# Attention exponentials issued one unit ahead, x loaded and squared in four pieces, eight gates spilled without their sigmoid

**Trace summary.** How to read it: one execution, slowest core, us unless ns; L and a number is a source line. 1 busy time by engine, 2 the same in 40 slices (tenths; PEclk the granted TensorE clock), 3 DMA queues, 4 the chain that set the end, 5 groups by cost and what they waited for, 6 DMA issues and landing times.

```text
span 1697.7 us, 26084 instructions
## 1 busy us (share of the span) xinstructions
PE 1510.4 (89%) x10789; PEld 1237.1 (73%) x10789; DVE 747.5 (44%) x1300; ACT 275.1 (16%) x537; POOL 113.2 (7%) x208
## 2 busy tenths in 40 slices
PE   3999899999989899788987789758979999999994
PEld 3887699988776678566765457647868888888883
DVE  4227665534635551343434221232156665466654
ACT  1004121111232100232333211200010000000000
POOL 0000000000000010200000023441000000000000
PEclk9999999999999889799989799958989999999997
DMA  4222301011231034842321058755312231322211
GB/s 159 75 75 79 97 21 39 6 51 51 60 112 41 25 143 155 143 104 64 94 64 43 19 180 272 227 152 173 104 50 75 100 124 38 112 69 81 87 63 50
DMA packets 65240, 156.14 MB, mean 92 GB/s; under 512 B 13425, under 2 KB 29874, under 8 KB 63810
## 3 DMA queue, kind: packets, MB, share of 16 engines
q1 hardware_dynamic: 44498, 98.06, 17.9%
q0 software_dynamic: 17168, 50.02, 9.9%
q10 hardware_dynamic: 3456, 6.39, 1.0%
HBM read 140.53 MB, written 18.04 MB: 93 GB/s over the span
## 4 chain that ended last, share of the span: by engine, by line
PE 84%; DVE 7%; ACT 4%; issue 2%; DMA 2%; SPq 0%; POOL 0%; ACTq 0%; DVEq 0%; POOLq 0%
PE PS L2084 24%; PE PS L251 20%; PE PS L241 15%; PE PS L1685 4%; PE PS L1431 2%; PE PS L1406 1%; PE PS L1437 1%; PE PS L587 1%; PE PS L586 1%; PE PS L574 1%; ACT arena L1466 1%; DMA arena<-gate_rows 1%; PE PS L266 1%; PE PS L531 1%; PE PS L1000 1%
## 5 line engine op out<-in xcount | busy, mean ns | idle before, releaser
L241 PE MATMUL PS<-xn,ring 128*128 128x260 f32 x1152 | 284.3, 402 | 20.0 <-DVE xn L333 5.8
L2084 PE MATMUL PS<-arena 128*128 128x260 f32 x1208 | 276.8, 384 | 0.0
L241 PEld LDWEIGHTS PS<-xn,ring 128*128 128x128 f32 x1152 | 226.8, 201 | 65.1 <-DVE xn L333 6.6
L2084 PEld LDWEIGHTS PS<-arena 128*128 128x128 f32 x1208 | 230.4, 191 | 35.7
L251 PE MATMUL PS<-xn,ring 128*128 128x260 f32 x928 | 206.9, 386 | 1.5 <-DVEq L260 1.5
L251 PEld LDWEIGHTS PS<-xn,ring 128*128 128x128 f32 x928 | 177.7, 192 | 29.4 <-DVEq L260 1.6
L251 PE MATMUL PS<-arena,ring 128*128 128x260 f32 x512 | 120.9, 398 | 2.2 <-DVE arena L1988 1.6
L251 PEld LDWEIGHTS PS<-arena,ring 128*128 128x128 f32 x512 | 101.4, 200 | 19.0 <-DVE arena L1988 2.0
L2084 PE MATMUL PS<-xn,arena 128*128 128x260 f32 x304 | 74.7, 390 | 8.7 <-DVE xn L2142 8.7
L2084 PEld LDWEIGHTS PS<-xn,arena 128*128 128x128 f32 x304 | 58.8, 194 | 18.3 <-issue 9.1
L1685 PE MATMUL PS<-arena 128*128 128x256 f32 x256 | 60.3, 396 | 5.3 <-issue 2.9
(11 more groups left out here) (475 smaller groups left out, 2093.9 us busy)
## 6 DMA issues: line engine op xcount, KB each, us to landing
ring<-in_w SPq DMA_DIRECT2D x73, 512.0 KB, 3.6
ring<-in_w_up SPq DMA_DIRECT2D x28, 512.0 KB, 4.4
arena<-in_pages SPq DMA_DIRECT2D x64, 192.0 KB, 3.8
arena<-in_pages POOLq DMA_DIRECT2D x64, 192.0 KB, 4.0
arena<-in_w_up SPq DMA_DIRECT2D x16, 512.0 KB, 4.5
gate_rows<-gst ACTq DMA_DIRECT2D x24, 260.0 KB, 4.2
arena<-gate_rows POOLq DMA_DIRECT2D x24, 260.0 KB, 3.6
ring<-in_w SPq DMA_DIRECT2D x24, 256.0 KB, 3.0
```

The source lines that it names most:

```text
L241: ins = nc.tensor.matmul(PS[:, 2 * bank + half, 0:HALF], weight(g, k), XN[:, k, half * HALF:(half + 1) * HALF], start=k == 0, stop=k == KT ...
L2084: ins = nc.tensor.matmul(product_ps(n, x), w[:, k * 128:(k + 1) * 128], src[:, k, :], start=k == 0, stop=k == kts - 1)
```

**Starting point.**

| | before |
|---|---|
| median of 3 runs, us | 1691.62 (1688.86 to 1699.05) |
| profiled execution, us | 1699.38 |
| its span, us | 1697.7 |
| TensorE matmuls busy | 1510.4 us, 89% |
| DVE busy | 747.5 us, 44% |
| ScalarE busy | 275.1 us, 16% |
| granted TensorE clock, mean | 0.933 |
| chain of work that ended last | TensorE 84%, DVE 7%, ScalarE 4%, issue 2%, DMA 2% |
| stretch 688 to 982 us (prompt attention): TensorE busy | 247.9 of 294 us |

**Computes.**

```python
def rmsnorm(x, g):
    y = xf * lax.rsqrt(jnp.mean(xf * xf, axis=-1, keepdims=True) + RMS_EPS)
    return y * g

def trunk_layer(x, lp, nsa_fn, m_state, r_state):
    h = rmsnorm(x, lp['norm1_g'])
    m_qk, m_v, m_o, m_if, a_q, a_kv, a_gate, r_cols, merge = split_last(h @ lp['w_in'], IN_SPLITS)
    y_m, m_new = mlstm_mix(...)
    y_a, nsa_new = nsa_fn(a_q, a_kv, a_gate)
    y_r, r_new = rwkv_mix(...)
    gates = jax.nn.sigmoid(merge).reshape(B, T, 3, D_MODEL)
    merged = (gates[:, :, 0] * (y_m @ lp['w_branch_m'])
              + gates[:, :, 1] * (y_a @ lp['w_branch_a'])
              + gates[:, :, 2] * (y_r @ lp['w_branch_r']))
    x = x + merged @ lp['w_out']
    gte, up = jnp.split(rmsnorm(x, lp['norm2_g']) @ lp['w_gate_up'], 2, axis=-1)
    return x + (silu(gte) * up) @ lp['w_down'], ...
```

**Change tried.** Three parts. In norm1, x is loaded in four DMAs of two tiles each on the queue that also carries the weights, ScalarE squares the first tile of a piece and DVE the second and adds the two, and TensorE accumulates four pairs of matmuls with ones in PSUM; the parameters are the first load of the other queue, and most of the constants are loaded behind x. In attn, ScalarE issues the exponentials of unit i+1 ahead of its copies of unit i. The gates with index 16 and up (those of the attention branch) are written to HBM as they are, and their sigmoid is taken on ScalarE in merge, behind their load.

```diff
@@ -47,6 +47,7 @@
 GATE_ORDER = [(m, b) for m in range(8) for b in (0, 2)] + [(m, 1) for m in range(8)]
 BRANCHES = [(m, b) for m in range(8) for b in (0, 2)]
 SOON = 12
+N_SIG = 16
 FILL_ITEMS = [(("gate", SOON + 3 * blk + x) if kind else ("branch", 4 * blk + x))
               for blk in range(4) for kind, x in ((1, 0), (0, 0), (1, 1), (0, 1), (0, 2), (1, 2), (0, 3))]

@@ -284,7 +285,10 @@

             if i:
                 act.wait_ge(*at("gate_out", i - 1))
-            nc.scalar.activation(halves(gst[:, :]), pair(bank), ACT.Sigmoid).then_inc(*step("act", "g_sig", i))
+            if i < N_SIG:
+                nc.scalar.activation(halves(gst[:, :]), pair(bank), ACT.Sigmoid).then_inc(*step("act", "g_sig", i))
+            else:
+                nc.scalar.copy(halves(gst[:, :]), pair(bank)).then_inc(*step("act", "g_sig", i))
             act.wait_ge(*so_far("act"))
             act.dma_start(gate_rows[i], gst[:, :]).then_inc(*moved("gate_out", i))

@@ -339,32 +343,40 @@
                 pe.wait_ge(*at(tag, "out", k))
                 part(pe, g, bank, range(k, k + 1))

+        X_PIECES = range(KT // 2)
+
         class Norm1:
             def pe(pe):
-                pe.wait_ge(*at("cn"))
-                norm_pe(pe, "norm1", SQ)
+                pe.wait_ge(*at("ones"))
+                for j in X_PIECES:
+                    pe.wait_ge(*at("norm1", "pair", j))
+                    for half in range(2):
+                        ins = nc.tensor.matmul(PS[:, 6 + half, 0:HALF], C("ones"), SQ[:, 2 * j + 1, half * HALF:(half + 1) * HALF],
+                                               start=j == 0, stop=j == KT // 2 - 1)
+                ins.then_inc(*step("pe", "norm1", "sum"))
                 first_product(pe, start["rwkv"], 0, "norm1")

             def act(act):
-                act.wait_ge(*at("x"))
-                squares_act(act, "norm1", X0, SQ, range(KT // 2, KT))
+                for j in X_PIECES:
+                    act.wait_ge(*at("x", j))
+                    nc.scalar.activation(SQ[:, 2 * j, :], X0[:, 2 * j, :], ACT.Square).then_inc(*step("act", "norm1", "square", j))
                 root_act(act, "norm1")

             def dve(v):
-                v.wait_ge(*at("x"))
+                for j in X_PIECES:
+                    v.wait_ge(*at("x", j))
+                    nc.vector.tensor_tensor(SQ[:, 2 * j + 1, :], X0[:, 2 * j + 1, :], X0[:, 2 * j + 1, :], ALU.mult).then_inc(*step("dve"))
+                    v.wait_ge(*so_far("dve"))
+                    v.wait_ge(*at("norm1", "square", j))
+                    nc.vector.tensor_tensor(SQ[:, 2 * j + 1, :], SQ[:, 2 * j + 1, :], SQ[:, 2 * j, :], ALU.add).then_inc(*step("dve", "norm1", "pair", j))
                 v.wait_ge(*at("prm"))
-                nc.vector.tensor_tensor(SQ[:, 0:4, :], X0[:, 0:4, :], X0[:, 0:4, :], ALU.mult).then_inc(*step("dve"))
-                v.wait_ge(*so_far("dve"))
-                v.wait_ge(*at("norm1", "square", KT - 1))
-                for n in (4, 2, 1):
-                    nc.vector.tensor_tensor(SQ[:, 0:n, :], SQ[:, 0:n, :], SQ[:, n:2 * n, :], ALU.add).then_inc(*step("dve", "norm1", "squares"))
-                    v.wait_ge(*so_far("dve"))
                 norm_dve(v, "norm1", X0, XN, "g1")

             def pool(p):
-                p.dma_start(region(0, KT * TOK), io["x"]).then_inc(*moved("x"))
-                p.dma_start(cn[:, :], io["cn"]).then_inc(*moved("cn"))
                 p.dma_start(prm[:, :], io["prm"]).then_inc(*moved("prm"))
+                p.dma_start(cn[:, 0:256], io["cn"][:, 0:256]).then_inc(*moved("ones"))
+                p.wait_ge(*at("x", KT // 2 - 1))
+                p.dma_start(cn[:, 256:NCN], io["cn"][:, 256:NCN]).then_inc(*moved("cn"))

 
         a = 0
@@ -465,6 +477,7 @@
                 for t in (11, 12, 13):
                     pe.wait_ge(*at("raw", t))
                 pe.wait_ge(*at("kk_squares"))
+                pe.wait_ge(*at("cn"))
                 bones(pe, TMPr, ("kk_sums",))
                 pe.wait_ge(*at("lora"))
                 soon_pe(pe, 1, 3, range(0, 4))
@@ -1451,20 +1464,27 @@
                                    PS[r, HBANK[c], 0:64].unsqueeze(1).broadcast_to([32, 2, 64])).then_inc(*step("act", "hid_x"))
                 act.wait_ge(*at("hid_t"))
                 nc.scalar.activation(HSG, PS[:, 0, 0:128], ACT.Sigmoid).then_inc(*step("act", "hid_sig"))
+
+                def exps(i):
+                    act.wait_ge(*at("nb", i))
+                    if i >= 2:
+                        n = KB_AT[(i - 2, UNITS[i - 2][0])]
+                        act.wait_ge(*at("pt_ps", n))
+                    W = (UNITS[i][0] + 1) * 128
+                    for j in range(4):
+                        nc.scalar.activation(Pb[i % 2][:, j, 0:W], PS[:, j, 0:W], ACT.Exp, bias=NBi[i % 2][:, j:j + 1], scale=SCALE,
+                                                      accum_out=SUMi[i % 2][:, j:j + 1]).then_inc(*step("act", "exp", i))
+
                 for i, (qt, jp, br) in enumerate(UNITS):
                     if jp == 0 and br == 0:
                         act.wait_ge(*at("cmp_sub", qt))
                         nc.scalar.activation(SCm, SCm, ACT.Exp).then_inc(*step("act", "cmp_exp", qt))
                         for x in range(2):
                             stall_act(act, stall_cmp(qt, x))
-                    act.wait_ge(*at("nb", i))
-                    if i >= 2:
-                        n = KB_AT[(i - 2, UNITS[i - 2][0])]
-                        act.wait_ge(*at("pt_ps", n))
-                    W = (qt + 1) * 128
-                    for j in range(4):
-                        nc.scalar.activation(Pb[i % 2][:, j, 0:W], PS[:, j, 0:W], ACT.Exp, bias=NBi[i % 2][:, j:j + 1], scale=SCALE,
-                                                      accum_out=SUMi[i % 2][:, j:j + 1]).then_inc(*step("act", "exp", i))
+                    if i == 0:
+                        exps(0)
+                    if i + 1 < len(UNITS):
+                        exps(i + 1)
                     for kb in range(qt + 1):
                         n = KB_AT[(i, kb)]
                         if n % 2:
@@ -1977,11 +1997,14 @@
                 pe.wait_ge(*so_far("pe"))

             def act(act):
+                for m in range(8):
+                    act.wait_ge(*at("gate_a_in", m))
+                    nc.scalar.activation(GA_IN[:, m, :], GA_IN[:, m, :], ACT.Sigmoid).then_inc(*step("act", "gate_a_sig", m))
                 squares_act(act, "norm2", X2, SQ2t, range(KT), "x2")

             def dve(v):
                 for m in range(8):
-                    v.wait_ge(*at("gate_a_in", m))
+                    v.wait_ge(*at("gate_a_sig", m))
                     v.wait_ge(*at("tile", start["merge"] + m))
                     nc.vector.tensor_tensor(halves(PR[m % 2]), pair(m % 4), halves(GA_IN[:, m, :]), ALU.mult).then_inc(*step("dve", "gated", m))
                     v.wait_ge(*so_far("dve"))
@@ -2275,7 +2298,9 @@
                 sp.dma_start(ring[:, g % RING * 1024:g % RING * 1024 + n], io["w"][g, :, 0:n]).then_inc(
                     *moved("weights", g, lane=g % RING))

-            sp.wait_ge(*at("x"))
+            for j in X_PIECES:
+                o = slice(2 * j * TOK, (2 * j + 2) * TOK)
+                sp.dma_start(region(0, KT * TOK)[:, o], io["x"][:, o]).then_inc(*moved("x", j, lane=j))
             for g in range(start["fill"]):
                 weights_in(g)
             sample_pages()
```

**Outcome.** Faster: a run takes 2.3% less time than it did.

The changed kernel takes 1654.43 us (median of 4 runs, 1652.89 to 1658.52) against 1692.87 us for the kernel before (median of 4 runs, 1688.86 to 1699.05): a ratio of 0.977, 95% interval 0.9742 to 0.9797, 38.4 us less. The profiled execution's span goes from 1697.7 to 1656.9 us, 40.8 us less.

What follows compares the result with a forecast made beforehand. The prediction took TensorE to bound the kernel, busy 89% of the span, so its removed idle time counts. It summed 1691.6 - 9.5 (head) - 25 (attention), merge 0, to about 1657 us, range 1644 to 1672.

Steps and rivals of the forecast that it cites:

- Head: Before the first weight product: x in pieces, parameters ahead and TensorE adding leave some 3 us instead of 12.6; -9.5 us.
- The wait at the scores: Attention: TensorE's 29.4 us of waits at the scores for the previous unit's exponentials nearly vanish with exponentials a unit ahead.
- ScalarE's copies behind the next exponentials: Attention: copies now stand behind the next unit's masked maximum and exponentials, mostly covered by fill matmuls; 7 us charged.
- The clock: Attention: idle time also costs TensorE clock, scores taking 3.79 us behind a long wait against 1.99; about 3 us back.
- Table loads: Attention: dropped table loads lie inside the same wait at the scores and are not counted twice.
- Merge: Merge: added sigmoids are needed one per product, where DVE idles 2 us for TensorE per tile; 0 us.
- the attention: Attention units: the scores' wait nearly gone, 7 us charged for copies, about 3 back from the clock; net -25 us.

**Why the forecast of 1657 us held, and where its sum was wrong.**

The main cause of the 38.4 us is that TensorE no longer stands idle in front of the attention scores. The attention runs as 16 units (one query block, pair of heads and branch each), between whose steps TensorE does fill products, weight products of the later merge. Exponentials issued one unit ahead cut the wait at the scores from 29.4 to 4.0 us, and less idle time gave TensorE a higher clock. The units went from 298.0 to 266.1 us, 31.9 of the profile's 40.8 us; the head, up to the first weight product, gave 9.3 us. With the exponentials ahead and nothing else the units took 280.8 us; with eight gates spilled without their sigmoid as well, 267.0 us.

- **Head: right in sum.** It was forecast that squares and sums behind the arriving pieces leave 3 us instead of 12.6 us between the last byte of x and the mean, worth 9.5 us. It was 4.1 us, since TensorE could start its sum only at 7.98 us, when the ones had landed, and took 5.16 us for it; x landed 0.9 us earlier, and the first product starts 9.3 us earlier (18.97 against 28.30 us). With the rest of the change and x in one piece, the kernel gained 28.7 us instead of 38.4.
- **The wait at the scores: right.** It was to nearly vanish; 4.0 us remain, one wait at the start of the units (696.91 us), where no earlier unit exists to hide the first exponentials; it was as long before.
- **ScalarE's copies behind the next exponentials: right in size.** 7 us were charged; their wait grew from 5.4 to 11.9 us, by 6.5. The fill products cover most of it.
- **The clock: the term was mis-sized, 3 us forecast and 15.4 us measured.** The same 1216 matmul records were busy 251.6 us before and 236.2 after, at a mean granted clock of 0.90 and 0.95. The forecast's rows for it were scores right behind a long wait (3.79 us at a granted clock of 0.50, the lower of the two levels, 1.2 GHz, against 1.99 us at 1.00, which is 2.4 GHz). The fill products that follow were slow too: behind a wait of 4.14 us one took 5.79 us where the next of its size took 3.67. That idle time is the cause was tested by filling the waits of the kernel before with matmuls whose result nobody reads: the order of the exponentials stayed as it was, yet the kernel's own matmuls were busy 19.7 us less at a clock of 0.97, the units became 13.6 us shorter and the kernel 19.0 us faster (ratio 0.989, 0.9865 to 0.9915). The Trainium skill, "TensorE: Matmul & The Clock Gate", section "What's actually happening", says that "the default state is throttled, and activity releases the throttle"; these runs agree, with a clock of 0.97 where the waits were filled and 0.90 where they were not.
- **Table loads: wrong.** The table loads that go when eight gates lose their sigmoid were put inside the wait at the scores, gone with it. With eight gates spilled without their sigmoid and nothing else changed, the units took 298.5 us, so in the old order dropping the loads was worth nothing there: the scores waited 4.1 us less, and a gate product, for its load, 4.7 us more. But with the exponentials ahead, a gate's spill (ScalarE's way of writing it to HBM) follows right behind them, and the sigmoid's table load (1.28 us) stands between them and the copies that TensorE needs next. The exponentials ahead alone left 280.8 us; both together 267.0. Of these 13.8 us, 4.6 are TensorE's wait for the spill (5.3 to 0.7 us), 1.4 the copies, 2.8 the gate load, which landed earlier and may be scatter, and 5.1 busy time of the same matmuls at a clock of 0.95 instead of 0.93. The whole kernels show 7.4 us of it (28.7 against 21.3 us less than before), with intervals that overlap. The Trainium skill, "ScalarE: Activation LUTs", section "What ACT_TABLE_LOAD costs", puts the load at about 1283 ns and a whole switch, with a drain, at about 2.66 us; the trace has 1.28 us for the load and no such drain: it starts 0.02 us behind the last exponential's work and the sigmoid 0.01 us behind it. The load's price was known; where it would stand after the reordering was not followed.
- **A new wait: missed.** One gate product's wait grew from 2.3 to 8.3 us. That product may write its PSUM bank only when the branch product before it has been multiplied by a gate, and that gate's load, issued at 723.25 us right behind the last of eight window stores (bulk copies of the sample tokens' window), had landed only by 739.0 us. It was issued late as well, since GpSimd stood 36.11 us between the seventh store and the eighth. With the stores spread between the gate loads, the gate products' waits fell from 9.1 to 1.7 us and the units from 266.1 to 258.9 us. In the kernel before, that load was as late (issued 45 us into the units, 15.0 us to land), but TensorE came to it later too. So about 7 us of the gain were given up to this load.
- **Merge: right.** The sigmoids there cost nothing: 534.8 us from merge to the end in both, and DVE idled 2.04 us for TensorE per product as before.

So the attention gained 31.9 us where 25 were forecast. A clock term five times too small (12.4 us) and a wait that was not listed, TensorE's for the scaled exponentials (6.3 to 2.1 us), outweighed the 4.0 us left at the scores and the missed growth of a gate product's wait (5.9 us). The total came close, and the pieces did not: the range held by the size of the two terms that were read from rows (the wait and the head), and that the total lies within 3 us is in part luck, by errors of opposite sign.

What held GpSimd between the stores is not shown, and the shares of late issue, queue order and shared DMA engines in the late gate load stay open. So does the cause of the 5.5 us that the kernel with filled waits gained outside the units; 3.5 of them lie in the sample stage, which took 172.9 to 178.8 us in the traces of these kernels though no edit touches it.

**What to carry to other kernels.**

Where one engine's long work stands between two steps of the bounding engine, issue it a step ahead, and then list anew what the moved instructions now stand in front of: copies, table loads and spills on the same engine become the next wait. Price idle time of TensorE at more than its length: here 16.5 us less idle time came with 15.4 us less busy time for the same matmuls. Two parts of a change can be worth more together than apart (17.2 us for the exponentials ahead and -0.5 us for the gates without their sigmoid, 31.0 us together in the attention units), so a part that gains nothing alone is not thereby idle in the whole.

**What the runs showed of the hardware that was not expected.**

- Adding 82 unneeded matmuls (37.3 us of TensorE work) to a kernel that TensorE bounds made it 19.0 us faster; 13.6 us of that lie in the stretch with the added matmuls, whose granted clock rose from 0.90 to 0.97.
- A 260 KB gate load issued behind eight stores of the window took 15.6 us to land, against a median of 3.2 us for the transfers of that buffer from 670 to 800 us; between the seventh and the eighth store GpSimd stood 36.11 us without a wait in its program.
